# A combined pool matrix and moved sample-state products in a hybrid decoder layer

### Which function is being tuned?

```python
h = rmsnorm(x, g_mix)
u, q, k, v, og, zr, ga, gb = split(h @ w_in)
# branch A: four channel groups, trailing windows of 2, 4, 8, 16 tokens
pooled = stack([(window_sum(u, w)) / w - u for w in (2, 4, 8, 16)])   # (B, T, 4, 128)
mixed = einsum('btgc,gcd->btgd', pooled, w_group)
y_a = (mixed.reshape(u.shape) * scale) @ w_pool_proj
# branch B: gated linear attention, 4 heads, keys of 64, values of 128, state S
o, S = gla(q, k, v, decay(zr), S)                # S = exp(b_last) * S + sum k exp(b_last - b) v
o = o * rsqrt(mean(o * o) + EPS) * g_gla_norm * silu(og)              # per head
y_b = o @ w_gla_proj
x = x + (sigmoid(ga) * y_a + sigmoid(gb) * y_b) @ w_out
x = x + swiglu(rmsnorm(x, g_ffn))
y = rmsnorm(x, g_final)
```

### What was edited?

Four things are changed together.

1. The per-group pool map and the per-channel scale are folded into the pool projection: the scaled group matrix is multiplied into w_pool_proj once, in the first pass ('wps' on GpSimd, 'wp' on TensorE with an eviction on ScalarE), and the result, wprime, is kept in SBUF for both passes. The products 'pm' over the tokens and their evictions go, and the second pass doesn't load that weight slab.
2. The sample-state products ('smp') are done two steps at a time, behind 'oS', behind each 'dS' of the first two groups, and once among the channel mixer's products. Their addition and decay ('smq') come later in the list. The keys' masks are a step of their own ('smk').
3. In the first pass the head scaling 'sC' comes behind 'sB' in a unit's steps. The attention output has three buffers in place of two. A bank of the second branch's gate is released at the first of its two VectorE operations.
4. At the end of the second pass two small additions for the last norm move from GpSimd to VectorE, and the last-but-one unit is scaled and stored in two halves.

Beside these, the sample tokens' pooling inputs are written by ScalarE straight into their window, and some buffers share or change their place.

```diff
-        first = [('a', 0), ('a', 3), ('a', 2), ('a', 1), ('ssb', 0)] if p == 0 else [('a', 3), ('a', 0), ('a', 2), ('a', 1)]
-        out += [(p, k, x) for k, x in first + [('a', j) for j in range(4, 12)]]
+        first = [('a', 0), ('a', 3), ('a', 2), ('a', 1), ('ssb', 0), ('a', 5)] if p == 0 else [('a', 3), ('a', 0), ('a', 2), ('a', 1)]
+        out += [(p, k, x) for k, x in first + [('a', j) for j in (4, 6, 7, 8, 9, 10, 11)]]
...
+            add(('wps',))
...
-            if 1 <= t <= nU:
+            if p and 1 <= t <= nU:
                 side.append(('sC', p, units[t - 1]))
             if t < nU:
                 side.append(('sB', p, units[t]))
                 if units[t] == 'S':
                     side[-1] += (jss,)
+            if not p and 1 <= t <= nU:
+                side.append(('sC', p, units[t - 1]))
...
                 add(('qk', p, 'B', j, jq))
                 yield 1.73
-                for b in (['A'] if has_s else ['A', 'B']):
-                    add(('pm', p, b, j))
-                yield 0.44
+                if has_s:
+                    for half in range(2):
+                        add(('wp', j, half, jp))
+                    yield 0.44
             drop(jq)
             if has_s:
-                for g in range(4):
-                    add(('pm', 0, 'T', g))
-                yield 0.2
+                drop(jp)
...
-                for g in range(4):
-                    add(('pm', 0, 'B', g))
-                    yield 0.22
...
             if u == 'S':
+                add(('smk', 0))
                 add(('oS', j0, j1))
+                add(('smp', 0))
...
-            add(('smp1', 0))
-            side += [('smp2', c) for c in range(8)]
             side += [('pf', k) for k in range(NX)]
             for k in range(8):
                 side += [('pfs', k), ('pfa', k)]
+            side.insert(12, ('smp', 4))
+            late.append(('smq', 0))
...
             ticks['n'] += 1
+            if late and ticks['n'] % 2 == 0:
+                add(late.pop(0))
             if ticks['n'] % 4 == 0 and side:
                 s = side.pop(0)
                 add(s)
+                if s[0] == 'smp':
+                    late.append(('smq', s[1]))
...
                         add(('dS', gi, *jd))
+                        add(('smp', 2 if gi == 0 else 6))
+                        late.append(('smq', 2 if gi == 0 else 6))
...
-                    add(('fl',))
                     add(('dn', (p, gi, 1, u, 256), 256, j1))
-                    add(('ff', p, wait.pop(0)))
+                    add(('fl',))
+                    add(('fh', wait[0], 0))
                     add(('fq', 2, 768, 256))
...
-    ofb = [sb(f"ofb{i}", [128, 512], BF16) for i in range(2)]
+    ofb = [sb(f"ofb{i}", [128, 512], BF16) for i in range(3)]
...
-            elif what == 'pm':
-                p, blk, g = s[1:]
-                c0, n = BLK[blk]
...
-                out = bank(('pm', p, blk, g), ('pmE', p, blk, g))
-                ins = e.matmul(out[:, 0:n], lhsT=wpg_b[:, g * 128:(g + 1) * 128], rhs=pooled[:, g, c0:c0 + n], start=True, stop=True)
+            elif what == 'wp':
+                g, half, j = s[1:]
+                slab(j, ('wp', g, half))
+                e.wait_ge(*at('wps'))
+                ins = e.matmul(bank(('wp', g, half), ('wpE', g, half))[:, :], lhsT=wg_s[:, g, :],
+                               rhs=w4(j)[:, g, half * 512:(half + 1) * 512], start=True, stop=True)
...
-                ins = feature(('g2',) + key, ('mg',) + key, lambda k: w4(j)[:, k, oc * 128:(oc + 1) * 128],
+                ins = feature(('g2',) + key, ('mg' if kind == 'a' else 'mgb',) + key,
+                              lambda k: (wprime if kind == 'a' else w4(j))[:, k, oc * 128:(oc + 1) * 128],
                               pooled if kind == 'a' else ofT, blk, K=4)
...
-            elif what == 'smp2':
-                c = s[1]
-                e.wait_ge(*at('smp1', c))
-                out = bank(('smp', c), ('smpA', c))
+            elif what == 'smp':
+                for c in (s[1], s[1] + 1):
+                    e.wait_ge(*at('smk', c))
+                    out = bank(('smp', c), ('smpA', c))
...
-            elif what == 'pm':
-                p, blk, g = s[1:]
-                c0, n = BLK[blk]
-                e.wait_ge(*at('pm', p, blk, g))
-                e.activation(out=pooled[:, g, c0:c0 + n], in_=ps('pm', p, blk, g)[:, 0:n], func=AF.Copy,
-                             scale=pscale_c[:, g:g + 1]).then_inc(*up('pool_out', 'pmE', p, blk, g))
+            elif what == 'wp':
+                g, half, j = s[1:]
+                e.wait_ge(*at('wp', g, half))
+                e.activation(out=wprime[:, g, half * 512:(half + 1) * 512], in_=ps('wp', g, half)[:, :],
+                             func=AF.Copy).then_inc(*up('pool_wo', 'wpE', g, half))
...
+            elif what == 'smq':
+                for c in (s[1], s[1] + 1):
+                    e.wait_ge(*at('smpA', c))
+                    for s2 in range(2):
+                        for c2 in range(2):
+                            x = Sall[:, c * 512 + (s2 * 2 + c2) * 128:c * 512 + (s2 * 2 + c2 + 1) * 128]
+                            e.activation(out=x, in_=x, func=AF.Copy,
+                                         scale=decS[:, c2, 2 * c + s2:2 * c + s2 + 1]).then_inc(*up('sample_st', 'smpD', c))
...
-                if unit_before(p, u, 2):
-                    e.wait_ge(*at('ofT', *unit_before(p, u, 2)))
-                if (p, u) == (0, 1):
+                if unit_before(p, u, 3):
+                    e.wait_ge(*at('ofT', *unit_before(p, u, 3)))
+                if (p, u) == (0, 2):
...
+            elif what == 'fl':
+                e.wait_ge(*at('fq', 0))
+                e.wait_ge(*at('fq', 1))
+                e.wait_ge(*at('y', 1, 0))
+                e.tensor_scalar(out=stat[:, 0:1], in0=gst[:, 0:1], scalar1=gst[:, 8:9], scalar2=EPS, op0=ALU.add,
+                                op1=ALU.add).then_inc(*up('last', 'last', 0))
+            elif what == 'fh':
+                u, half = s[1:]
+                xh = xres[:, u, half * 512:(half + 1) * 512]
+                e.wait_ge(*at('rstd', 'fin', 1, u))
+                e.wait_ge(*at(*x_last[u, half]))
+                e.scalar_tensor_tensor(out=xh, in0=xh, scalar=stat[:, u * 8 + 2:u * 8 + 3], in1=gfin_bc[:, half * 512:(half + 1) * 512],
+                                       op0=ALU.mult, op1=ALU.mult).then_inc(*up('norm', 'yh', u, half))
...
+            elif what == 'wps':
+                e.wait_ge(*at('d_cs'))
+                e.wait_ge(*at('d_wpg'))
+                e.tensor_tensor(out=wg_s[:, :, :], in0=wg_f.rearrange("p (g c) -> p g c", g=4),
+                                in1=pscale_c.unsqueeze(2).to_broadcast([128, 4, 128]), op=ALU.mult).then_inc(*up('pool_ws', 'wps'))
```

More of the change, by code:

```diff
@@ L301, in plan @@
             jss = take(0, 'ssb', 0)
+            jp = take(0, 'a', 5)
             for j in range(4):
@@ L328, in dense @@
                 yield 1.73
-                for b in (['A'] if has_s else ['A', 'B']):
-                    add(('pm', p, b, j))
-                yield 0.44
+                if has_s:
+                    for half in range(2):
+                        add(('wp', j, half, jp))
+                    yield 0.44
             drop(jq)
             if has_s:
-                for g in range(4):
-                    add(('pm', 0, 'T', g))
-                yield 0.2
+                drop(jp)
             j0 = take(p, 'a', 4)
-            jp = take(p, 'a', 5)
             if has_s:
-                for i, cost in enumerate(gate(p, 'a', 0, j0, jp, cols[:1])):
+                for i, cost in enumerate(gate(p, 'a', 0, j0, None, cols[:1])):
                     if i < 5:
@@ L345, in dense @@
                 flush()
-                for g in range(4):
-                    add(('pm', 0, 'B', g))
-                    yield 0.22
-                yield from gate(p, 'a', 0, j0, jp, cols[1:])
+                yield from gate(p, 'a', 0, j0, None, cols[1:])
             else:
-                yield from gate(p, 'a', 0, j0, jp, cols)
+                yield from gate(p, 'a', 0, j0, None, cols)
             drop(j0)
             j1 = take(p, 'a', 6)
-            yield from gate(p, 'a', 1, j1, jp, cols)
+            yield from gate(p, 'a', 1, j1, None, cols)
             drop(j1)
-            drop(jp)
             held['b0'] = take(p, 'a', 7)
@@ L397, in plan @@
         add(('n2t', p, order[-1]))
-        side = []
+        side, late = [], []
         if has_s:
-            add(('smp1', 0))
-            side += [('smp2', c) for c in range(8)]
             side += [('pf', k) for k in range(NX)]
@@ L488, in plan @@
                     add(('fq', 1, 512, 256))
+                    add(('dn', (p, gi, 1, u, 256), 256, j1))
                     add(('fl',))
-                    add(('dn', (p, gi, 1, u, 256), 256, j1))
-                    add(('ff', p, wait.pop(0)))
+                    add(('fh', wait[0], 0))
```

(117 more changed lines are left out.)

9 lines of the change are left out of this document (2 added, 7 removed).

### Where does the old version spend its time?

How to read it: one execution, slowest core, us unless ns; L and a number is a source line. 1 busy time by engine, 2 the same in 40 slices (tenths; PEclk the granted TensorE clock), 3 DMA queues, 4 the chain that set the end, 5 groups by cost and what they waited for, 6 DMA issues and landing times.

```text
span 889.6 us, 14630 instructions; the slowest of 8 cores (887.1 to 889.6 us)
## 1 busy us (share of the span) xinstructions
PE 864.2 (97%) x4901; PEld 442.0 (50%) x4901; DVE 425.3 (48%) x701; ACT 259.9 (29%) x519; POOL 133.7 (15%) x249
## 2 busy tenths in 40 slices
PE   5999899999999999999999999999999999999996
PEld 2444566654664566456644444444444444444443
DVE  4675565656435323432257765565641421231246
ACT  4573533223322223012235533332221011101123
POOL 5545122002100001000112001110210000000012
PEclk9999999999999999999999999999999999999999
DMA  8984782549929834945795984472862935352503
GB/s 201 221 150 64 107 146 43 79 98 178 144 55 174 177 48 82 170 81 91 101 213 139 207 201 67 66 113 48 131 108 43 155 68 90 55 93 48 95 33 157
DMA packets 57275, 100.94 MB, mean 113 GB/s; under 512 B 40866, under 2 KB 41506, under 8 KB 50036
## 3 DMA queue, kind: packets, MB, share of 16 engines
q0 software_dynamic: 10768, 66.72, 46.2%
q1 hardware_dynamic: 46436, 33.31, 15.2%
HBM read 140.12 MB, written 11.53 MB: 170 GB/s over the span
## 4 chain that ended last, share of the span: by engine, by line
PE 91%; DMA 3%; issue 1%; DVE 1%; ACT 1%; POOL 1%; DVEq 0%; ACTq 0%; POOLq 0%
PE ps L711 58%; PE ps L719 29%; DMA xres<-xp 2%; DMA ring<-w_f 1%; PE ps L727 1%; PE ps L882 1%; PE ps L809 0%; POOL gst L1500 0%; PE ps L872 0%; PE ps L849 0%; PE ps L798 0%; PE ps L883 0%; PE ps L986 0%; PE ps L836 0%; DVE ofb L1377 0%
## 5 line engine op out<-in xcount | busy, mean ns | idle before, releaser
L711 PE MATMUL ps<-hT,ring 128*128 128x512 bf16 (+3 forms) x2720 | 503.6, 342 | 2.9 <-DVE R L1397 1.5
L711 PEld LDWEIGHTS ps<-hT,ring 128*128 128x128 bf16 x2720 | 260.4, 98 | 227.7 <-issue 8.2
L719 PE MATMUL ps<-ring,R 128*128 128x512 bf16 (+1 forms) x968 | 209.7, 377 | 0.0
L1451 DVE TENSOR_TENSOR R<-ps,sgt 128x364 bf16<-128x364 f32 (+2 forms) x110 | 65.6, 597 | 233.1 <-PE ps L711 225.2
L719 PEld LDWEIGHTS ps<-ring,R 128*128 128x128 bf16 x968 | 94.1, 98 | 112.5 <-issue 1.6
L1168 ACT ACTIVATE sgt<-ps 128x364 f32<-128x364 f32 (+2 forms) x110 | 57.4, 522 | 313.4 <-PE ps L711 310.4
L1460 DVE TENSOR_TENSOR xres<-xres,ps 128x512 f32<-128x512 f32 (+1 forms) x97 | 65.7, 680 | 64.5 <-PE ps L719 64.5
L1134 ACT ACTIVATE sgt<-ps 128x364 f32<-128x364 f32 (+2 forms) x80 | 41.7, 522 | 103.5 <-PE ps L711 71.3
L711 PE MATMUL ps<-R,ring 128*128 128x364 bf16 (+2 forms) x320 | 70.2, 342 | 1.1 <-ACT R L1095 0.6
L997 ACT ACTIVATE R<-xres 128x1024 bf16<-128x1024 f32 (+2 forms) x42 | 43.5, 1035 | 80.3 <-DVE xres L1407 41.4
L1530 POOL DMA_DIRECT2D ring<-w_f x34 | 18.7, 550 | 288.0 <-PE ps L711 192.6
(11 more groups left out here) (145 smaller groups left out, 505.3 us busy)
## 6 DMA issues: line engine op xcount, KB each, us to landing
ring<-w_f POOLq DMA_DIRECT2D x30, 1024.0 KB, 12.3
ring<-w_a POOLq DMA_DIRECT2D x23, 1024.0 KB, 11.3
y_p<-xres SPq DMA_DIRECT2D x15, 512.0 KB, 2.6
xres<-xp POOLq DMA_DIRECT2D x8, 512.0 KB, 11.8
R<-xp SPq DMA_DIRECT2D x8, 512.0 KB, 8.3
xres<-xp SPq DMA_DIRECT2D x8, 512.0 KB, 32.9
ring<-w_f POOLq DMA_DIRECT2D x4, 768.0 KB, 12.0
R<-sgla SPq DMA_DIRECT2D x2, 1024.0 KB, 11.8
```

Of the source, the lines that this page charges most:

```text
L711: ins = e.matmul(out, lhsT=wk(k), rhs=src[:, k, c0:c0 + n], start=(k == 0), stop=(k == K - 1))
L719: ins = e.matmul(out, lhsT=src[:, k, c0:c0 + r], rhs=rk(k), start=(k == 0), stop=(k == K - 1))
L1451: e.tensor_tensor(out=actb[:, f, c0:c0 + n], in0=ps('fu', *key)[:, 0:n], in1=sgt[si][:, 0:n], op=ALU.mult).then_inc(*up('act', 'act', *key))
```

### How fast was the old version?

| | before |
|---|---|
| median of 3 runs | 890.72 us (890.6 to 891.74) |
| the profiled execution | 891.6 us |
| its span, slowest core | 889.6 us (cores 887.1 to 889.6) |
| TensorE busy | 864.2 us, 97%, 4901 products |
| VectorE busy | 425.3 us, 48% |
| ScalarE busy | 259.9 us, 29% |
| GpSimd busy | 133.7 us, 15% |
| chain that ended last | TensorE 91%, DMA 3%, VectorE, ScalarE and GpSimd 1% each |
| granted TensorE clock | 0.997 to 0.999 on all cores |

### What did the forecast say?

TensorE was taken to bound the kernel, busy for 97% of the span; the terms -1.8 - 0.9 - 1.5 - 0.5 + 1.2 = -3.5 us gave 887.2 us, range 884.4 to 889.8 us.

### Did it help?

New time over old: 1.0125, so slower.

The changed kernel is slower by a little over 1%: 901.61 and 903.46 us beside 891.23 us of the kernel before, a ratio of 1.0125 with a 95% interval of 1.0097 to 1.0153. Two more executions, near 1057 us, ran in a state in which the cores of one die show a granted clock of 0.82 to 0.84; they are left out of every comparison here. The forecast was 887.2 us, in a range of 884.4 to 889.8 us.

The account below looks back on a forecast made before the run.

Parts of the forecast that it names:

- The way to a slower end: Paired decays hold ScalarE and VectorE at four places, two held banks stop TensorE 1.5 us each: about 893 us; slower 0.07.
- Fewer pool products: Pool map: eight full-width products fewer in the second pass, 1.72 us, and four small ones, about 0.1: -1.8 us.
- Waits in the recurrence: First pass's state recurrence: TensorE's 2.5 us of waits for gate merging and scores on VectorE shorten, -1.5 us.
- Sample products beside 64-column ones: Sample-state products: eight groups become four blocks, three beside 64-column products, -0.9 us.
- a wait of 1.2 us for their masked keys: First sample-state products, right behind the sample output projection: TensorE waits for keys masked after a normalization, +1.2 us.
- the boundaries: Gaps around groups of sample-state products among other products: about 0.13 us each, beyond the products' own estimated time.
- The end, with two additions moved to VectorE: End of kernel: 1.64 us GpSimd addition moves to VectorE, half of the last-but-one unit is stored last, -0.5 us.

### Why was the prediction wrong?

**The main cause, which the prediction had no term for: when the weight slabs are loaded.** The prediction summed products, gaps and waits of engines and came to -3.5 us; it counted work beside TensorE only where a row showed TensorE waiting for it, and it did not ask when the slabs' loads would start or what else was using the DMA engines then. Since the combined matrix is made early, the pool projection's ring buffer is free at 95 us, and three weight slabs are requested together in place of two. They hold the DMA engines until about 117 us, the transposes of the attention output wait behind them, and the fourth slab, requested at 119 us, meets the pile. On five of eight cores a transpose then takes 24.8 to 40.8 us from issue to landing at worst (18.8 to 20.5 us on the other three), VectorE has no free output buffer, and TensorE stands for 4.9 to 18.1 us. With the ring buffer given back as late as before, and all else of the change in place, the kernel took 883.35 us in place of 901.61 and 903.46 us (ratio to the kernel before 0.9896 in place of 1.0125). With the three slabs left together and only the fourth put off, it took 883.75 us. The kernel before, given the traffic of one more slab at 95 us, went from 891.74 to 900.61 us.

The queues show how. From 100 to 116 us of core 3, GpSimd's queue sent 329 packets with 2.43 MB and SP's queue 269 packets with 0.06 MB: nearly packet for packet, though one kind is some thirty times as large as the other. From 104 us on, with the transposes queued, it was 251 beside 251. The Trainium skill's page "DMA: Bandwidth & Descriptors", section "Queues, rings and completion order", says that each DMA engine goes round the queues that have work, one packet at a time. The trace agrees, with 251 beside 251. This is why transposes wait behind slabs; it does not say why both queues nearly stop once the fourth slab meets the pile, which stays open.

**The way to a slower end was looked for in the wrong place.** The prediction named the samples' paired decays, which would hold ScalarE and VectorE and with them PSUM banks, for about 893 us. No such loss shows: from the sample output projection to the last sample product of the first pass, core 4 took 472.6 - 221.8 = 250.8 us before and 467.5 - 216.7 = 250.8 us after (the two start times below; before, then after).

```profile
L727 PE MATMUL ps<-ring,R x60: 379/379/403, 221.8 to 472.6; 128*64 128x512 bf16 x60
L740 PE MATMUL ps<-ring,R x60: 379/379/403, 216.7 to 467.5; 128*64 128x512 bf16 x60
```

The time was lost in the recurrence, from a queue that no engine's row names.

**The terms themselves, on core 4, which had no stall (887.1 us before, 879.5 us after, -7.6 us):**

- *Fewer pool products, forecast at -1.8 us, nearly all in the second pass:* right. From the last sample product of the first pass to the last residual addition it gained 2.0 us (472.6 to 879.99 before, 467.5 to 872.91 after).
- *Waits in the recurrence, forecast at -1.5 us:* right in kind, mis-sized. All 3.7 us of waits between 84 and 162 us went; the prediction had seen 2.5 us of them. TensorE reached the sample output projection 5.1 us earlier (221.8 to 216.7); most of the other 1.4 us comes from the first 60 us, in which TensorE was busy for 49.17 us in place of 47.83 us, a gain that the prediction had no term for and whose cause stays open. With the slabs requested as in the kernel before and three buffers, putting the head scaling back ahead of the state update cost nothing that can be measured (883.99 us, ratio 0.9897 beside 0.9896), so that was a wrong reason; taking the third buffer away in place of that gave 886.07 us, 2.1 us more. The rest lies with the fewer evictions, the pool products no longer in the way or the earlier bank release, which were not separated.
- *Sample products beside 64-column ones, forecast at -0.9 us, and a wait of 1.2 us for their masked keys:* right together. The masks' wait measured 0.8 us and a wait for a bank 0.2 us, while the stretch as a whole is unchanged, so the boundaries gave back about 1.0 us.
- *The end, with two additions moved to VectorE, forecast at -0.5 us:* right. From the start of the last residual addition to the end of the span it was 887.1 - 879.99 = 7.1 us and is 879.5 - 872.91 = 6.6 us.

So the change holds a gain of about 8 us, twice what was forecast, and the slab order costs more than that on the cores where the stall occurs. As the kernel's time is that of its slowest core, three undisturbed cores of eight do not help.

### What carries over to other kernels?

When a buffer comes free earlier, ask what transfer that starts, and what else needs the DMA engines then: here one weight slab requested some 28 us earlier, and the next some 30 us earlier, cost the slowest core about 20 us, more than the 8 us that the rest of the change gained. Look at the time from issue to landing of small transfers on the way to TensorE, not only at whether the weights arrive in time. And look at all cores first: spans from 879.5 to 900.3 us said that the work was fine and a shared resource was not.

### What did the runs show of the hardware?

- A pile of small transposes and a weight slab under way together can all but stop each other: 30 GB/s over 16 us on core 3 with both queues busy, 0.36 us for a packet of SP's queue. In the kernel with the old slab order, core 3 from 132 to 144 us, the same queue, with no slab beside it, sent 1088 packets with a share of 10.8%, so 0.108 x 16 x 12 us / 1088 = 0.02 us each. Whether a core falls into this varies: in one execution five of eight did, and three with the same requests did not; in the next, six took 889.4 to 902.1 us, core 3 not among them. On core 4, from 120 to 130 us, transposes and the same slab shared the engines at 174 GB/s. Why the packets become so slow stays open; the mix was avoided, not taken apart.
- A stall costs more than its wait. On core 3 the granted clock was 1.00 up to 128 us, went to 0.50 (1.2 GHz) after TensorE had stopped, and was still there when the work came back at 142.1 us; a second stop of 3.9 us took it down again, and the core lost 20.8 us with waits of 16.3 us.
